# First four units on the unnormed operand, in an eight-core hybrid conv/attention kernel

## The chip, the cores and the metric

The kernel runs on the 8 cores of one Trainium2 chip, as one program on all of them, each with its own share of the tokens and no exchange between cores. The metric is the device time of the slowest core, in microseconds (us).

Names of engines: TensorE (PE in the profile, its weight loads PEld), VectorE (DVE), ScalarE (ACT), GpSimd (POOL), and SyncE (SP), whose queue issues nearly all transfers.

## The reference, cut to what matters

Two layers over 512 latent tokens (an 8 x 64 grid) and 256 context tokens, width 1024. The change touches the first steps of layer 0:

```python
def rmsnorm(x, g):
    inv = lax.rsqrt(jnp.mean(x * x, axis=-1, keepdims=True) + RMS_EPS)
    return (x * inv) * g

sh1, sc1, gt1, sh2, sc2, gt2 = split(silu(c) @ ada_w[i] + ada_b[i], 6)   # for the latent tokens
csh1, csc1, ...              = split(silu(c_ctx) @ ada_w[i] + ada_b[i], 6)  # for the context
h = rmsnorm(x, norm1_g[i]) * (1.0 + sc1) + sh1        # ctx the same with csh1, csc1
b_gate, c_gate, v = jnp.split(h @ conv_in_w, 3, axis=-1)
y = (b_gate * depthwise_conv(c_gate * v, conv_w)) @ conv_out_w
x = x + gt1 * y
x = x + gt2 * (square(relu((rmsnorm(x, norm2_g[i]) * (1 + sc2) + sh2) @ w1)) @ w2)
```

Layer 1 has neighbourhood attention in place of the convolution; the output is rmsnorm(x, final_g) of the latent tokens. All is float32.

## The kernel before

**Layout.** Channels lie on the 128 partitions in 8 tiles (k = 0 to 7), tokens along the free axis. A core has 8 rows of 25 grid columns (its 8, their window and one more on each side for the convolution: 200) and all 256 context tokens, 456 columns (`TOKH`); after the convolution 440 (`TOK`). The first part of a token tile has one set of shift and scale, the context part another, so most steps on a tile are two instructions, for 200 and 256 columns.

**Precision.** Each product is made of three float32r products: activations are split into a high and a low part (h_hi `HH`, h_lo `HL`), weights too (w_hi `WH` by ScalarE, w_lo `WL` by VectorE, 4 buffers of each), and a result is w_hi h_hi + w_lo h_hi + w_hi h_lo.

**Units.** The weights come in units of 512 KB. A unit is one output tile of 128 channels: 8 tiles times 3 products, 24 matmuls, collected in one PSUM bank. Units 0 to 23 are the convolution's input (in turns c gate, v, b gate of one channel tile), 24 to 31 its output, then the MLP. From unit 4 on, TensorE makes one unit after the other (`narrow_units`, its matmul is line 727). ScalarE's `split_hi` and VectorE's `split_lo` of unit u + 3 are done in the turn of unit u, and between them VectorE makes the `ada` products (line 1135): the shifts, scales and gates that are needed later are made on VectorE as row sums of `ada_w` tiles (`ada_tiles`) times rows of silu(c), 128 in all, handed out over the units by `ada_per_unit`. Each engine runs its instructions in the order in which the program has them; what one waits for, it waits for with all that stands behind it.

**The start** is different: shift and scale of layer 0's first norm (`ADA_PE`, 16 tiles, the `ada_pe` transfers, a pair for each k) are made on TensorE. For each k: `terms(k)` (32 small matmuls, line 610), ScalarE's copy `ada_parts` (line 935), `sums(k)` (4 matmuls, line 619), VectorE's two small steps (lines 1188, 1191), and then h of tile k: VectorE's `normed` = x * scale * inverse (line 1200), ScalarE's h_hi = `normed` + shift (line 940), VectorE's h_lo (line 1204). The inverse root comes before all that: squares by ScalarE (line 906), added by VectorE (line 1168), mean squares on TensorE (lines 676, 680), root, reciprocal, and rows of the inverse over all partitions on TensorE (line 690). Units 0 to 3 are made side by side, tile by tile as h arrives, in an order written out by hand (`START_STEPS`: "hi" is w_hi times h_hi and h_lo, "lo" is w_lo times h_hi, "warm" are filler matmuls on ones, line 662). `START_LOADS` is the order of the transfers at the start. The silu rows that VectorE's ada products need are made by TensorE (line 600) and copied by ScalarE (line 927).

**The next norms** (n = 1, 2) already work on an operand that is not normed: h_hi and h_lo are made of x * scale without the inverse (lines 922, 1219), the shift stands in two more columns behind the tokens (lines 1228, 1230), and the results in PSUM are multiplied by the rows of the inverse, `INV`, when they are read (line 1242); the two last columns then give what the shift adds.

Of the kernel before, what the change touches and what calls it, by code (L numbers as in the profile page):

```python
# [72 lines left out]
START_STEPS = [("warm", 2), ("hi", 0, (0,)), ("hi", 0, (1,)), ("lo", 0, (0,)), ("terms", 1), ("warm", 1), ("sums", 1),  # L73
# [66 lines left out]
ADA_START = 2  # L140
# [63 lines left out]
def bank_plan():  # L204
# [14 lines left out]
    for ev in EVENTS:  # L219
        what = ev[0]  # L220
        if what == "start":
            use(("silu", 0), "act", 0)
            use(("silu", 1), "act", 1)
            use(("silu", 2), "act", 2)
            use(("silu", 3), "act", 3)
# [1415 lines left out]
```

## Time and profile before

| | us |
|---|---|
| device time, three runs | 710.11, 711.62, 711.5 (median 711.5) |
| the profiled execution's own time | 711.94 |
| its span on the slowest core (core 2) | 710.2 |
| spans of the eight cores | 707.5 to 710.2 |
| TensorE busy | 694.0 (98%) |
| VectorE busy | 456.5 (64%) |
| ScalarE busy | 271.1 (38%) |
| GpSimd busy | 63.1 (9%) |
| moved by DMA | 156.61 MB, 221 GB/s in the mean |

The shares are averages over stages. The start ends where TensorE's rows go from line 634 (units 0 to 3) to line 727 (unit 4), at 59.09 us. A row of the trace gives start and length of an instruction (or of a run of like ones); in brackets stands how long its engine was idle ahead of it, and what ended that. A matmul's length holds its way through the array, so that matmuls overlap: their distance from start to start is the price of one.

### The profile page before, as it was taken

What the parts mean: (1) busy time and instruction counts of PE and PEld (TensorE: products, weight loads), DVE (VectorE), ACT (ScalarE), POOL (GpSimd) and SP (SyncE); (2) the same over time, 40 slices, a digit from 0 to 9 for tenths busy, and PEclk for the clock granted to TensorE, in tenths of its full rate; (3) what the DMA queues carried; (4) which work ended last, traced back from release to release, by engine and by line L of the source; (5) the groups of instructions that cost most, each with busy time, mean ns of one, the idle gap of its engine ahead of it and who ended that gap; (6) DMA issues with size and microseconds to landing.
All of it is one profiled execution on the core that took longest, in us unless ns stands there. A gap on an engine that the chain in (4) does not pass through costs nothing.

```text
span 710.2 us, 9797 instructions; the slowest of 8 cores (707.5 to 710.2 us)
## 1 busy us (share of the span) xinstructions
PE 694.0 (98%) x3678; PEld 587.0 (83%) x3678; DVE 456.5 (64%) x784; ACT 271.1 (38%) x457; POOL 63.1 (9%) x54
## 2 busy tenths in 40 slices
PE   5999999999999999999999999999999999999996
PEld 3688899999999999999999999999999689754333
DVE  4467999999968898669955897575642445430002
ACT  5423242334537521652145423564323534312111
POOL 0000100103003200220012100220020000000000
PEclk9799999999999999999999999999999999999998
DMA  8998687978536587358867899734259865899970
GB/s 241 335 310 255 198 240 209 304 209 258 170 90 194 164 241 232 119 178 237 228 188 222 241 325 312 195 117 131 89 161 336 234 219 148 249 325 334 323 251 15
DMA packets 42958, 156.61 MB, mean 221 GB/s; under 512 B 4768, under 2 KB 5152, under 8 KB 42784
## 3 DMA queue, kind: packets, MB, share of 16 engines
q1 hardware_dynamic: 42768, 155.24, 71.3%
q0 software_dynamic: 144, 0.75, 0.4%
q8 instruction: 29, 0.48, 0.3%
q14 instruction: 17, 0.14, 0.1%
HBM read 155.71 MB, written 0.26 MB: 220 GB/s over the span
## 4 chain that ended last, share of the span: by engine, by line
PE 91%; DMA 4%; DVE 3%; issue 1%; SPq 0%; ACT 0%; DVEq 0%; ACTq 0%
PE ps L727 66%; PE ps L766 10%; PE ps L748 5%; DMA ada_tiles<-adas 3%; PE ps L772 2%; DMA ada_pe<-adas 2%; PE ps L634 1%; DVE ada_products L1135 1%; PE ps L840 1%; PE ps L610 1%; PE ps L824 1%; PE ps L662 1%; PE ps L668 1%; PE ps L690 1%; DVE w_lo L1121 1%
## 5 line engine op out<-in xcount | busy, mean ns | idle before, releaser
L727 PE MATMUL ps<-h_hi,w_hi 128*128 128x442 f32 (+1 forms) x480 | 175.5, 368 | 1.4 <-DVE w_lo L1121 1.4
L727 PE MATMUL ps<-h_hi,w_lo 128*128 128x442 f32 (+1 forms) x480 | 174.4, 366 | 0.0
L727 PE MATMUL ps<-h_lo,w_hi 128*128 128x442 f32 (+1 forms) x480 | 174.0, 365 | 0.0
L1135 DVE CUSTOM_DVE_ANT_0 ada_products<-ada_tiles,silu_rows 128x1024 f32<-128x1024 f32 x128 | 165.9, 1296 | 5.2 <-DMA ada_tiles<-adas 2.3
L897 ACT ACTIVATE w_hi<-raw_own 128x1024 fp32r<-128x1024 f32 x105 | 109.7, 1051 | 116.6 <-PE ps L727 108.5
L1121 DVE TENSOR_TENSOR w_lo<-raw_own,w_hi 128x1024 fp32r<-128x1024 f32 x105 | 130.4, 1244 | 10.6 <-ACT w_hi L897 10.2
L727 PE MATMUL ps<-g_hi,w_hi 128*128 128x440 f32 x320 | 116.2, 363 | 0.0
L727 PE MATMUL ps<-g_hi,w_lo 128*128 128x440 f32 x320 | 116.1, 363 | 0.0
L727 PE MATMUL ps<-g_lo,w_hi 128*128 128x440 f32 x320 | 115.7, 362 | 0.0
L727 PEld LDWEIGHTS ps<-h_hi,w_hi 128*128 128x128 f32 x480 | 90.4, 189 | 10.2 <-issue 3.1
L727 PEld LDWEIGHTS ps<-h_lo,w_hi 128*128 128x128 f32 x480 | 90.6, 189 | 7.2
L727 PEld LDWEIGHTS ps<-h_hi,w_lo 128*128 128x128 f32 x480 | 90.5, 189 | 6.9 <-issue 0.2
L727 PEld LDWEIGHTS ps<-g_hi,w_hi 128*128 128x128 f32 x320 | 60.2, 188 | 4.0
L727 PEld LDWEIGHTS ps<-g_lo,w_hi 128*128 128x128 f32 x320 | 60.1, 188 | 4.2
L564 POOL TENSOR_TENSOR g_lo<-relu,g_hi 128x440 fp32r<-128x440 f32 x32 | 40.5, 1266 | 257.2 <-ACT relu L978 257.2
L727 PEld LDWEIGHTS ps<-g_hi,w_lo 128*128 128x128 f32 x320 | 60.0, 188 | 3.8
L1242 DVE TENSOR_TENSOR scaled_by_inverse<-ps,inv_rows 128x442 f32<-128x442 f32 x32 | 19.8, 618 | 60.6 <-PE ps L727 60.6
L974 ACT ACTIVATE relu<-scaled_by_inverse 128x184 f32<-128x184 f32 x64 | 27.2, 472 | 67.7 <-DVE scaled_by_inverse L1242 67.7
L1381 DVE TENSOR_TENSOR normed_queries<-ps,ada 128x256 f32<-128x256 f32 x4 | 1.7, 424 | 70.2 <-PE ps L772 70.2
L1285 DVE SCALAR_TENSOR_TENSOR x_kept<-ps,ada,x_kept 128x184 f32<-128x184 f32 x80 | 32.1, 441 | 15.2 <-PE ps L727 12.9
L1242 DVE TENSOR_TENSOR scaled_rows<-ps,inv_rows 128x442 f32<-128x442 f32 x16 | 9.7, 618 | 30.2 <-PE ps L727 22.6
L559 POOL TENSOR_TENSOR g_lo<-conv_g,g_hi 128x440 fp32r<-128x440 f32 x8 | 11.3, 1414 | 150.7 <-ACT g_hi L948 150.7
(187 smaller groups left out, 669.0 us busy)
## 6 DMA issues: line engine op xcount, KB each, us to landing
raw_own<-wts SPq DMA_DIRECT2D x120, 512.0 KB, 5.6
ada_tiles<-adas SPq DMA_DIRECT2D x80, 512.0 KB, 5.3
ada_pe<-adas SPq DMA_DIRECT2D x16, 512.0 KB, 18.4
raw_w<-wts SPq DMA_DIRECT2D x14, 512.0 KB, 14.0
raw_h<-wts SPq DMA_DIRECT2D x14, 512.0 KB, 15.2
raw_ada<-wts SPq DMA_DIRECT2D x12, 512.0 KB, 10.1
raw_g<-wts SPq DMA_DIRECT2D x9, 512.0 KB, 13.7
raw_x<-wts SPq DMA_DIRECT2D x9, 512.0 KB, 17.6
```

The source lines that it names most:

```text
L559: pool.tensor_tensor(GL[:, t, :], GF[:, t % 2, :], GH[:, t, :].bitcast(F32), ALU.subtract).then_inc(g_lo, 1)
L564: pool.tensor_tensor(GL[:, s, :], AA[:, s % 2, :], GH[:, s, :].bitcast(F32), ALU.subtract).then_inc(g_lo, 1)
L727: mm = pe.matmul(dst[:, 0:tok], narrow(split, u)[:, k, :], act_[:, k, 0:tok], start=(k == 0 and pass_ == 0), stop=(k == KT - 1 and pass_ = ...
L748: mm = pe.matmul(bank(("v", 4 * half + c))[:, 0:TOK + 2], wide(split, u)[:, kk, c * P:(c + 1) * P], h[:, k, 0:TOK + 2], start=(k == 0 and ...
L766: mm = pe.matmul(dst[kk * NQ:(kk + 1) * NQ, :], queries[:, k0 + kk, :], raw[:, kk, :], start=first, stop=last)
L772: mm = pe.matmul(dst[:, j * NQ:(j + 1) * NQ], src(j), STACK, start=True, stop=True, skip_group_check=True)
L897: act.activation(WH[:, u % SPLITS, :], RAWS[PLACE_OF[u][0]][:, :], ACT.Copy).then_inc(hi_done, 1)
L974: ins = act.activation(RR[:, s % 2, a:b], RV[:, s % 2, a:b], ACT.Relu, bias=RV[:, s % 2, TOK + cond:TOK + cond + 1])
L1121: dve.tensor_tensor(*lo_parts(u)).then_inc(lo_done, 1)
L1135: dve.tensor_tensor_reduce(JUNK[:, :], AR[:, n % ADA_SLOTS, :], CB[:, cond, :], 1.0, 0.0, ALU.mult, ALU.add, ACC[:, cond, tile:tile + 1]). ...
L1242: dve.tensor_tensor(dst, src[:, 0:TOK + 2], INV[:, :], ALU.mult).then_inc(dve_free, 1)
L1285: ins = dve.scalar_tensor_tensor(X[:, k, a:b], y[:, a:b], ADA[:, 0, cond, gate + k:gate + k + 1], X[:, k, a:b], ALU.mult, ALU.add)
```

## The change

Units 0 to 3 no longer wait for the inverse root.

- In the start, h_hi and h_lo of tile k are made of x * (1 + scale) * g alone, and two columns behind the 456 hold the shift of the latent and of the context tokens. Products of units 0 to 3 have 458 columns.
- Squares, root and inverse are done among the first tiles (`SQUARES_AT`, `ADDED_AT`; steps "ms" and "inv").
- Behind the products of units 0 to 3, each tile is made again in the same place, normed and shifted as before, for units 4 to 23 (`normed_lo`, `normed_hi`): tiles 0 to 4 in the turns of tiles 3 to 7 (`NORMED_AT`), tiles 5 to 7 in the turns of units 0 and 1 (`NORMED_WITH`). Unit 4 waits for them tile by tile.
- Results of units 0 to 3 are multiplied by the rows of the inverse into a buffer `TV` by VectorE, and read from there, the shift's column added.
- The fillers are taken out, the order of the steps and of the transfers at the start is another; the ada products begin at 0 done in the start in place of 2, with one more in unit 1 and one more in the last unit of the convolution's output.

```diff
-START_LOADS = [("pair", 0), ("unit", 0), ("unit", 1), ("pair", 1), ("unit", 2), ("pair", 2), ("unit", 3)]
+START_LOADS = [("pair", 0), ("x", 0), ("unit", 0), ("pair", 1), ("unit", 1), ("x", 1), ("pair", 2), ("x", 2), ("unit", 2),
+               ("x", 3), ("unit", 3)]
 START_LOADS += [("pair", k) for k in range(3, KT)]
-START_STEPS = [("warm", 2), ("hi", 0, (0,)), ("hi", 0, (1,)), ("lo", 0, (0,)), ("terms", 1), ("warm", 1), ("sums", 1),
-               ("warm", 1), ("terms", 2), ("hi", 1, (0, 1)), ("sums", 2), ("lo", 1, (0,)), ("lo", 0, (1,)), ("lo", 1, (1,)), ("hi", 0, (2,)), ("hi", 1, (2,)), ("terms", 3),
...
+START_STEPS = [("terms", 0), ("sums", 0), ("silu", 0), ("silu", 1), ("hi", 0, (0,)), ("terms", 1), ("lo", 0, (0,)),
+               ("sums", 1), ("silu", 2), ("silu", 3), ("hi", 0, (1,)), ("hi", 1, (0,)), ("lo", 1, (0,)), ("lo", 0, (1,)),
+               ("hi", 1, (1,)), ("lo", 1, (1,)), ("terms", 2), ("sums", 2), ("hi", 2, (0, 1)), ("lo", 2, (0, 1)),
+               ("hi", 0, (2,)), ("hi", 1, (2,)), ("hi", 2, (2,)), ("lo", 0, (2,)), ("lo", 1, (2,)), ("lo", 2, (2,)), ("ms", 0),
+               ("hi", 0, (3,)), ("hi", 1, (3,)), ("hi", 2, (3,)), ("terms", 3), ("lo", 0, (3,)), ("lo", 1, (3,)),
+               ("lo", 2, (3,)), ("sums", 3), ("inv", 0), ("hi", 3, (0, 1, 2, 3)), ("terms", 4), ("lo", 3, (0, 1)),
+               ("sums", 4), ("lo", 3, (2, 3)), ("terms", 5), ("hi", 4, (0, 1)), ("sums", 5), ("hi", 4, (2, 3)), ("lo", 4),
...
+SQUARES_AT = {0: (0, 1), 1: (2, 3), 2: (4, 5, 6, 7)}
+ADDED_AT = {0: (1,), 1: (2, 3), 2: (4, 5, 6)}
+NORMED_AT = {3: (0,), 4: (1,), 5: (2,), 6: (3,), 7: (4,)}
+NORMED_WITH = {0: (5,), 1: (6, 7)}
...
-ADA_START = 2
+ADA_START = 0
-        return (1, 1, 2, 2)[u]
+        return (1, 2, 2, 2)[u]
...
-        return (2, 2, 2, 1, 1, 1, 1, 0)[u - U_CONV_OUT]
+        return (2, 2, 2, 1, 1, 1, 1, 1)[u - U_CONV_OUT]
...
 # ScalarE
+            def normed_hi(k):
+                act.wait_ge(t_done, 2 * k + 2)
+                if k < KT - 1:
+                    act.wait_ge(tile_used, k + 1)
+                else:
+                    act.wait_ge(units_done, FIRST)
+                for cond, (a, b) in enumerate(((0, LH), (LH, TOKH))):
+                    ins = act.activation(HH[:, k, a:b], T1[:, k % 2, a:b], ACT.Identity, bias=ADA[:, 0, cond, k:k + 1])
+                ins.then_inc(hh2_done, 1)
             def first_norm():
-                root(0, TWH, TT)
                 for k in range(KT):
                     act.wait_ge(ada_mm, k + 1)
                     act.activation(PARTS[:, k % 2, :], bank(("ada", k))[:, 0:2 * P], ACT.Copy).then_inc(parts_set, 1)
-                    if k == 0:
-                        split_hi(0)
-                    for cond, (a, b) in enumerate(((0, LH), (LH, TOKH))):
-                        act.wait_ge(t_done, 2 * k + cond + 1)
-                        ins = act.activation(HH[:, k, a:b], T1[:, k % 2, a:b], ACT.Identity, bias=ADA[:, 0, cond, k:k + 1])
-                    ins.then_inc(hh_done, 1)
+                    act.wait_ge(first_set, k + 1)
+                    for cond, (a, b) in enumerate(((0, LH), (LH, TOKH))):
+                        ins = act.activation(HH[:, k, a:b], XH[:, k, a:b], ACT.Copy, scale=AM[:, 0, cond, k:k + 1])
+                    ins.then_inc(hh_done, 1)
+                    if k == 0:
+                        silu_rows(0)
+                        silu_rows(1)
                     if k < FIRST - 1:
-                        split_hi(k + 1)
+                        split_hi(k)
+                    if k == 1:
+                        silu_rows(2)
+                        silu_rows(3)
+                    for square_k in SQUARES_AT.get(k, ()):
+                        square(0, square_k, XH[:, square_k, :], TOKH, (xh_in[square_k // 2], 16))
+                    if k == FIRST - 2:
+                        root(0, TWH, TT)
+                        split_hi(FIRST - 1)
+                    if k == 3:
+                        act.wait_ge(inv_done, 1)
+                        act.activation(INV[:, 0:TOKH], bank(("inv", 0))[:, 0:TOKH], ACT.Copy).then_inc(act_free, 1)
+                    for tile in NORMED_AT.get(k, ()):
+                        normed_hi(tile)
...
 # VectorE
+            def normed_lo(k):
+                dve.wait_ge(*freed(("inv", 0)))
...
+                for cond, a, b in first_parts:
+                    dve.scalar_tensor_tensor(T1[:, k % 2, a:b], XH[:, k, a:b], AM[:, 0, cond, k:k + 1],
+                                             INV[:, a:b], ALU.mult, ALU.mult).then_inc(t_done, 1)
+                dve.wait_ge(hh2_done, k + 1)
...
+                for cond, a, b in first_parts:
+                    ins = dve.scalar_tensor_tensor(HL[:, k, a:b], T1[:, k % 2, a:b], ADA[:, 0, cond, k:k + 1],
+                                                   HH[:, k, a:b].bitcast(F32), ALU.add, ALU.subtract)
+                ins.then_inc(hl2_done, 1)
             def first_norm():
...
+                    dve.wait_ge(hh_done, k + 1)
+                    for cond, a, b in first_parts:
+                        dve.scalar_tensor_tensor(HL[:, k, a:b], XH[:, k, a:b], AM[:, 0, cond, k:k + 1],
+                                                 HH[:, k, a:b].bitcast(F32), ALU.mult, ALU.subtract)
...
+                    if k < FIRST - 1:
                         split_lo(k)
-                    for op in {KT - 2: (0,), KT - 1: (1,)}.get(k, ()):
-                        ada_product(op)
+                    for square_k in ADDED_AT.get(k, ()):
+                        add_square(0, square_k, TOKH)
+                    if k == FIRST - 2:
+                        inverse(0, TWH, TT)
+                        split_lo(FIRST - 1)
+                    for tile in NORMED_AT.get(k, ()):
+                        normed_lo(tile)
...
             def unit(u):
+                if u < FIRST:
+                    dve.wait_ge(units_done, u + 1)
+                    dve.tensor_tensor(TV[u % 2][:, :], bank(("unit", u))[:, 0:TOKH + 2], INV[:, :], ALU.mult).then_inc(dve_free, 1)
                 if u < U_CONV_OUT and (u % 3 == 1 or u == U_CONV_OUT - 1):
                     conv(u)
...
                     split_lo(u + FIRST)
                 elif u > FIRST:
                     split_lo(split_next(u))
+                for tile in NORMED_WITH.get(u, ()):
+                    normed_lo(tile)
                 for op in ada_order(u):
                     ada_product(op)
...
 # TensorE
-                    narrow_units([u], HH, HL, TOKH)
+                    narrow_units([u], HH, HL, TOKH, (hh2_done, hl2_done, 0) if u == FIRST else None)
```

ScalarE's `unit(u)` has `normed_hi` of the same tiles at its end. The transfer of `x` (four parts of two tiles), which stood ahead of all pairs, is now among `START_LOADS`; the table of constants moves behind unit 4 and the first two `ada_tiles`.

## Rows read from the trace of the kernel before

**Rows 1.** The cores: span of the slowest core, mean granted TensorE clock.
```profile
core 2: 710.2 us, clock 0.989
```

**Rows 2.** Windows: busy time of PE, PEld, DVE, ACT, POOL, granted clock, DMA share, GB/s.
```profile
20.00:25.00 5.00, 5.00 (x12) 2.83 (x12) 3.17 (x7) 1.85 (x3) 0.00 (x0) 0.50 0.98 321
...
170.00:200.00 30.00, 30.00 (x151) 28.14 (x150) 29.57 (x54) 14.35 (x25) 4.19 (x1) 1.00 0.68 206
```

**Rows 3.** The chain of waits in order of time: start, length, what.
```profile
2.12 0.43 SPq L469
...
4.33 11.80 DMA ada_pe<-adas
```

**Rows 4.** TensorE's waits from 59 to 710 us: total, times, longest.
```profile
PE ps L727 <- DVE w_lo L1121: 1.4, 2, 1.1
```

**Rows 5.** Timeline from 56 to 81 us, ScalarE, VectorE and TensorE: start, length, instruction.
```profile
56.44 1.06 ACT L897 ACTIVATE w_hi<-raw_own 128x1024 fp32r<-128x1024 f32 x1 [1.69 <-PE ps L634]
...
61.16 1.23 DVE L1135 CUSTOM_DVE_ANT_0 ada_products<-ada_tiles,silu_rows 128x1024 f32<-128x1024 f32 x1 [2.33 <-DMA ada_tiles<-adas]
...
72.43 2.16 DVE L1135 CUSTOM_DVE_ANT_0 ada_products<-ada_tiles,silu_rows 128x1024 f32<-128x1024 f32 x1
...
79.38 1.22 DVE L1121 TENSOR_TENSOR w_lo<-raw_own,w_hi 128x1024 fp32r<-128x1024 f32 x1
...
80.75 0.45 PE L727 MATMUL ps<-h_hi,w_hi 128*128 128x456 f32 x1 [1.09 <-DVE w_lo L1121]
```

**Rows 6.** Timeline of TensorE, tiles 4 to 7 of the start.
```profile
42.52 1.08 PE L610 MATMUL ps<-ada_pe,silu_c 128*32 128x128 f32 x32
...
44.45 0.50 PE L619 MATMUL ps<-pick,ada_parts 128*128 128x2 f32 x4
...
50.35 1.08 PE L610 MATMUL ps<-ada_pe,silu_c 128*32 128x128 f32 x32
```

**Rows 7.** Transfers: second `x` part's landing; the 16 `ada_pe` issues, and their landings.
```profile
x_with_neighbours<-xh SPq DMA_DIRECT2D x1, 456.0 KB, 6.9
...
L515 SPq DMA_DIRECT2D ada_pe<-adas x16: 532/896/4815, 3.5 to 24.2; - x16
...
DMA to landing us min/median/max: 10.3/18.4/23.0
```

**Rows 8.** Timeline of ScalarE and VectorE, tiles 4 and 5 of the start.
```profile
43.66 0.38 ACT L935 ACTIVATE ada_parts<-ps 128x256 f32<-128x256 f32 x1 [0.67 <-PE ps L610]
46.01 0.90 ACT L940 ACTIVATE h_hi<-normed,ada 128x200 fp32r<-128x200 f32 x2 [1.96 <-DVE normed L1200]
...
41.08 0.17 DVE L1188 TENSOR_TENSOR ada<-ps,params 128x4 f32<-128x4 f32 x1 [0.84 <-PE ps L619]
41.28 0.23 DVE L1191 TENSOR_SCALAR scale_terms<-ada,params 128x2 f32<-128x2 f32 x1
41.64 0.81 DVE L1200 SCALAR_TENSOR_TENSOR normed<-x_with_neighbours,scale_terms,ps 128x200 f32<-128x200 f32 x2
43.03 0.82 DVE L1204 SCALAR_TENSOR_TENSOR h_lo<-normed,ada,h_hi 128x200 fp32r<-128x200 f32 x2 [0.58 <-ACT h_hi L940]
```

**Rows 9.** Timeline of TensorE, the first 25 us.
```profile
6.05 6.67 PE L600 MATMUL ps<-silu_diagonals,ones 128*128 128x512 f32 x8 [6.05 <-DVE silu_diagonals L1436]
...
14.27 0.94 PE L680 MATMUL ps<-ones,squares 128*114 128x1 f32 x8
16.17 1.94 PE L610 MATMUL ps<-ada_pe,silu_c 128*32 128x128 f32 x32 [0.96 <-DMA ada_pe<-adas]
...
19.88 0.87 PE L619 MATMUL ps<-pick,ada_parts 128*128 128x2 f32 x4
20.62 3.76 PE L662 MATMUL ps<-ones 128*128 128x512 f32 x4
```

**Rows 10.** Lines 1230 and 1242: count, shortest/median/longest ns, first and last start.
```profile
L1230 DVE TENSOR_TENSOR h_lo<-ada,h_hi x2: 175/176/177, 198.1 to 476.9; 128x16 fp32r<-128x16 f32 x2
...
L1242 DVE TENSOR_TENSOR scaled_rows<-ps,inv_rows x16: 606/619/620, 531.8 to 612.9; 128x442 f32<-128x442 f32 x16
```

More of the change, by code:

```diff
@@ L87 @@
     assert made == [(k, u) for k in range(KT) for u in range(FIRST)]
+LAST_USE = [max(n for n, step in enumerate(START_STEPS) if step[0] in ("hi", "lo") and step[1] == k) for k in range(KT)]
+assert LAST_USE == sorted(LAST_USE)
+SQUARES_AT = {0: (0, 1), 1: (2, 3), 2: (4, 5, 6, 7)}
+ADDED_AT = {0: (1,), 1: (2, 3), 2: (4, 5, 6)}
+NORMED_AT = {3: (0,), 4: (1,), 5: (2,), 6: (3,), 7: (4,)}
+NORMED_WITH = {0: (5,), 1: (6, 7)}
 def mlp1_units():
@@ L221, in bank_plan @@
         if what == "start":
[L222 to L225, printed above, removed]
+            for b in range(4):
+                use(("silu", b), "act", b)
             use(("ms", 0), "act", 6)
+            use(("inv", 0), "act", 7)
             for k in range(KT):
                 use(("ada", k), "dve", 4 + k % 2)
-            use(("inv", 0), "dve", 7)
             for u in range(FIRST):
-                use(("unit", u), "act" if u % 3 == 0 else "dve", among=6)
+                use(("unit", u), "dve", among=6)
         elif what == "norm":
@@ L282, in build @@
     o_h = o_x + KT * TOK
-    o_g = o_h + 2 * KT * TOKH
+    o_g = o_h + 2 * KT * (TOKH + 2)
     o_w = o_g + 2 * KT * TOK
@@ L515, in _ @@
                         sp.dma_start(ADP[j][:, :, :], adas[ADA_PE[j]].rearrange("p (k n) -> p k n", k=KT)).then_inc(adp_in[k], 16)
+                elif what == "x":
+                    sp.dma_start(XH[:, 2 * k:2 * k + 2, :], xh[:, 2 * k:2 * k + 2, :]).then_inc(xh_in[k], 16)
                 else:
                     load(k)
+            load(FIRST)
+            ada_load(0)
+            ada_load(1)
             sp.dma_start(CO[:, P:NCONST], consts[:, P:NCONST]).then_inc(tables_in, 16)
-            load(FIRST)
-            for n in range(ADA_START // 2):
-                ada_load(n)
-            units, tiles = FIRST + 1, ADA_START // 2
+            units, tiles = FIRST + 1, 2
             for u in range(UNITS):
@@ L621, in sums, with products @@
                     mm.then_inc(sums_mm, 1)
-                for b in range(4):
-                    silu_rows(b)
-                mean_squares(0)
-                terms(0)
-                inverse_rows(0)
-                sums(0)
-                dsts = [claim(("unit", u)) for u in range(FIRST)]
-                def products(k, split, act_, us):
+                dsts = {}
+                def products(step, k, split, act_, us, ends_tile):
                     for u in us:
+                        if u not in dsts:
+                            dsts[u] = claim(("unit", u))
                         last = k == KT - 1 and split is WL
-                        mm = pe.matmul(dsts[u][:, 0:TOKH], narrow(split, u)[:, k, :], act_[:, k, :],
+                        mm = pe.matmul(dsts[u][:, 0:TOKH + 2], narrow(split, u)[:, k, :], act_[:, k, :],
                                        start=(k == 0 and split is WH and act_ is HH), stop=last)
@@ L656, in start @@
                             wait_split(pe, u)
-                        products(k, WL, HH, us)
-            def warm_up(times, b):
-                for _ in range(times):
-                    pe.matmul(PS[:, b, :], ONES[:, :], free(ONES[:, 0:1], [[0, 4], [1, P]]), start=True, stop=True,
-                              skip_group_check=True)
+                        products(step, k, WL, HH, us, True)
             def keep_busy(times, b):
@@ L1006, in unit @@
                     split_hi(split_next(u))
+                for tile in NORMED_WITH.get(u, ()):
+                    normed_hi(tile)
                 if u == U_V + 5:
@@ L1318, in unit @@
                     split_lo(split_next(u))
+                for tile in NORMED_WITH.get(u, ()):
+                    normed_lo(tile)
                 for op in ada_order(u):
```

132 lines of the change are left out of this document (81 added, 51 removed), and 6 rows, old and new, of the table START_STEPS.

## The prediction

> **What bounds the kernel now.** I read the cores first: the slowest takes 710.2 us [rows 1] of the profiled execution's 711.94, which is 0.4 above the median of the runs, 711.5. Next the windows [rows 2]: from 170 to 200 us TensorE is busy for all of the time and VectorE for 29.57 of 30 us, so behind the start both are full up to the first norm. The chain of waits [rows 3] has 11.8 us on the transfer of the first `ada_pe` pair, and from there TensorE nearly without a break; after the start and ahead of the first norm TensorE waits for VectorE's `w_lo` alone, 1.4 us in all [rows 4]. What the change does must therefore show by the time unit 8 starts, 80.75 us: from there TensorE runs on, and a later start of unit 8 moves the end one for one.
>
> Up to there I use two marks [rows 5]. The first is the last product of unit 0, after which ScalarE can split unit 4 (it starts at 56.44). The second is VectorE's `w_lo` of unit 8, which ends at 80.60 and releases TensorE. The way to the first mark has the landing of the first pair, at 16.1, as an early link, and from about 30 us on TensorE's own queue at 3.92 us per tile (`terms` 5 at 42.52, `terms` 7 at 50.35, two tiles apart) [rows 6]. Transfers allow little better: the last of the 16 is issued at 24.2 and lands 23.0 later, at 47.3 [rows 7], 3 us ahead of its use.
>
> **The change, part by part. (a) The first pair** stands behind 0.2 MB in place of 2.0, so it is complete with 1.2 MB. In the old order 1.1 MB had landed with the second `x` part, at 2.12 + 6.9 = 9.0 [rows 3, 7]. I take 10.0 for the pair (8.5 to 11).
>
> **(b) Tiles 0 to 2.** Now the order written out for ScalarE decides. In each turn it does `parts`, h_hi, copies of silu rows or squares, and a weight split, and TensorE's `terms` of the next tile stand behind products that need that split. Prices: `parts` 0.38, h_hi 0.90, VectorE's two small steps 0.43 (41.08 to 41.51) [rows 8]; weight split 1.06, `w_lo` 1.22 (1.15 to the next instruction) [rows 5]. TensorE is slow at first: eight silu passes took 6.67, 0.85 each from start to start, though the clock column is at 1.00 there, and `terms` took 1.94 against 1.08 later, `sums` 0.87 against 0.50 [rows 6, 9]. The walk, each time an end:
> Tile 0: terms 11.9, parts 12.4, sums 13.3, h_hi 14.7. TensorE makes two silu rows by 16.7, ScalarE copies them and splits unit 0 by 18.3; two products and terms 1 end at 21.0.
> Tile 1: sums 22.4, h_hi 23.7, split of unit 1 24.7, two more silu rows and their copies 26.4; TensorE's nine products and terms 2 end at 28.6.
> Tile 2: sums 29.5, h_hi 30.9, split of unit 2 31.9; then four squares, the last two of which wait for VectorE's adds behind h_lo and `w_lo`: 34.9. Mean squares (two groups of 0.9), root, and only then the split of unit 3: 37.9. TensorE's six products (0.207 each) and terms 3 stand behind that split: with parts and sums 41.3.
> This has TensorE slow until 25 us, as it was before. Were it fast from the first instruction, the same walk gives 36.8; slow until 45, 47.3.
>
> **(c) Tiles 3 to 7.** ScalarE does `parts`, h_hi and then `normed_hi` of an older tile. The last waits for VectorE's `normed`, which stands behind h_lo, which waits for h_hi; and the next `parts` stands behind `normed_hi`, though its `terms` are long done. So all of it is one line per tile: small steps 0.43, h_hi 0.90, h_lo 0.82 with its two columns (0 to 0.18 by L1230 [rows 10]; I take 0.1), `normed` 0.82, `normed_hi` 0.90, parts 0.38, sums 0.50. The sum is 4.85, with handoffs 4.95, against 3.92 now [rows 6, 8]. The new steps have the shapes and operands of the old h_hi, h_lo and `normed`, so these rows price them. Four turns, the first with the inverse rows in it, are 20.0: sums 7 at 61.3. Small steps, h_hi, h_lo and a few products later unit 0 is done, at 64.3, where it was 56.4: **+7.9**. Bounds: +1.9 (TensorE fast, pair at 8.5) and +13.9 (slow until 45).
>
> **(d) From unit 0's end to `w_lo` of unit 8.** Before: 56.4 to 80.6, 24.2 us, with 2.33 of VectorE's waiting for a transfer in it [rows 5]. After the change VectorE's queue there holds: the rest of tile 4's second h_lo, 2.0; four multiplications by the inverse, 0.60 each (0.62 by L1242 [rows 10], less overlap), 2.4; five `w_lo`, 5.75; tiles 5, 6 and 7, each `normed` 0.76, ScalarE's turn about 1.05, h_lo 0.76, 7.7; nine ada products at 1.24, 11.2, where eight stood before (two done early now come later, one of them ahead of unit 8), and 0.95 for the one that took 2.16 in place of 1.22 [rows 5]; gates, taps and memsets 4.2. The sum is 34.3: **+10.1**. None of it is hidden: VectorE has nothing else to wait for there, and TensorE stands behind the same queue. Unit 4 must wait for tile 6 until 12.3 us after unit 0's end, while TensorE is there after 7.6: it stops for about 4.7 us, which is part of the 10.1.
>
> **(e) Clock.** The granted clock was at 0.50 from 16 to 25 us, after pauses of TensorE of 0.7 and 1.0, and came back after nine busy us, 3.8 of them the four filler passes [rows 2, 9]. The stop in unit 4 can bring the slow level back. Unit 5 would then cost 24 x (0.385 - 0.207) = 4.3 more, of which 1.9 is hidden, since unit 8 waits for `w_lo` anyway. Bounds 0 and 4.7 (half of the nine us); I take **+2.0**. The Trainium skill, "TensorE: Matmul & The Clock Gate", Part 1, has the throttled clock as the default, which only activity releases; it speaks against taking fillers out. By it alone, slow for all of the tiles up to 45 us and after the stop, the sum would be 13.9 + 10.1 + 4.7 = 28.7, an estimate; at the full pace throughout it would be 3.4 + 10.1 = 13.5.
>
> **(f) The rest.** One ada product now stands just ahead of the first norm, where VectorE is full [rows 2]: 0 to 1.2, I take **+0.4**. Two more columns in 456 for 96 products: 0.1. The fillers leave TensorE's queue, but in (b) TensorE's waits for ScalarE stand in their place: nothing; if those waits were gone, it would be a gain of at least 3.8. Loads of units 4 to 9 and the first `adas` tiles land from 48 us, ahead of their use after 64: nothing (it was 2.33, in (d)). The table of constants, moved back, is waited for first at the norm near 200 us, and the moved buffer of scaled rows is used from 531.8 on [rows 10]: nothing.
>
> Sum: 7.9 + 10.1 + 2.0 + 0.5 = 20.5 on 711.9, 732.4; less the 0.4 to the median, **732**. This case's own range, from 1.9 + 10.1 to 13.9 + 10.1 + 4.7 + 1.3, is 724 to 742.
>
> **Rivals.** (i) ScalarE's line doesn't bind and only landings do: terms 7 at 47.4, unit 0's end 5.3 later (6.05 now, less most of `normed`), 52.7, so -3.7, with (d) 718. For it: transfers are the only thing now within 3 us of TensorE. Against: the order of ScalarE's queue. 0.10. (ii) The slow level lasts through tiles 3 to 7: a tile then takes 1.94 + 0.87 + 12 x 0.385 = 7.4 of TensorE, more than 4.95, four times: +9.8, some 742. For it: without fillers TensorE is busy for 3.8 of 4.95. Against: at the slow level it would be busy throughout, as it was when the clock came back. This is how the clock page's rule would show. 0.08. (iii) Faster: landings set the start (-3.7) and the work of (d) falls into VectorE's idle time; it decides from where less than 3.7 of the 10.1 is left, and all hidden the end is near 708. For it: VectorE idles 0.84 ahead of tile 4's small steps, and more per tile later [rows 8]. Against: the four multiplications and tiles 5 to 7 can't be done before the units which they serve or read are done, and behind these VectorE is full. 0.04. (iv) Gain and loss cancel: 0.02.
>
> **How the numbers follow.** The likeliest case has 0.76. The range 717 to 744 takes in (i), (ii) and the bounds of the unknown costs. A measurement of this kernel tells about 0.2%, 1.4 us, from no change. Faster 0.04, same 0.02, slower 0.94.
>
> **What would show it.** Right, if the first `terms` start near 10 us; if `sums` of tiles 3 to 7 stand 4.95 apart, with `parts` directly behind `normed_hi` on ScalarE; if unit 0 ends near 64; if TensorE stops for 4 to 5 us inside unit 4 and again ahead of unit 8; if unit 8 starts near 100, and nothing differs after it. Wrong, if a tile's turn takes 3.9, if unit 4 runs through, or if the clock stays at 1.00 (then 730 or less).

## The result, and the profile after

The changed kernel is slower: 1.0367 times the time before, 95% interval 1.0305 to 1.043. Of its four runs (733.79, 791.53, 739.93, 825.14 us) the two long ones had the cores of one die at a lower clock and are left out of the ratio, as are such runs of the experiments. On 711.5 us the ratio gives 737.6, where 732 was predicted. The profiled execution took 733.79 with a span of 731.7 on its slowest core, 21.5 above the span before [rows 1]; 20.5 was predicted. In the run of 739.93, which is not the profiled one, six cores have spans of 729.8 to 731.9, as in the profiled one; core 2 (737.8) and core 7 (734.3), at clock 0.975, are longer, and what they spent that on is not known.

The cores, the slowest one:

```profile
core 2: 731.7 us, clock 0.982
```

The chain of waits, its first long pieces (start, length, what). The first pair lands at 9.2, where it landed at 16.1 [rows 3], and `terms` of tile 0 start at once:

```profile
2.10 7.06 DMA ada_pe<-adas
9.29 1.97 PE ps L623 x32
```

What TensorE waited for longest, the kernel over (total, times, longest). Before, between the start and the first norm, it had waited for `w_lo` alone [rows 4]. Now there are two stops for `normed_hi` (line 947, ScalarE's high part of a tile made again) inside unit 4, five waits for `parts` and three for the split of a weight (line 906):

```profile
PE ps L623 <- DMA ada_pe<-adas: 9.3, 1, 9.3
PE ps L736 <- ACT h_hi L947: 5.0, 2, 4.1
PE ps L632 <- ACT ada_parts L955: 3.9, 5, 1.2
PE ps L643 <- ACT w_hi L906: 3.5, 3, 1.6
PE ps L736 <- issue: 1.8, 2, 1.1
...
PE ps L736 <- DVE w_lo L1159: 1.0, 1, 1.0
```

The timeline of tiles 5 and 6 of the start, ScalarE and VectorE, the rows that answer to [rows 8]. Ahead of `normed_hi` (line 947) ScalarE waits 1.76 us for VectorE's `normed`, and `parts` (line 955) has no bracket: it stands directly behind `normed_hi`. The small steps (line 1241) are 4.92 apart:

```profile
52.21 0.86 ACT L947 ACTIVATE h_hi<-normed,ada 128x200 fp32r<-128x200 f32 x2 [1.76 <-DVE normed L1226]
52.98 0.36 ACT L955 ACTIVATE ada_parts<-ps 128x256 f32<-128x256 f32 x1
54.03 0.17 DVE L1241 TENSOR_TENSOR ada<-ps,params 128x4 f32<-128x4 f32 x1
...
57.12 0.86 ACT L947 ACTIVATE h_hi<-normed,ada 128x200 fp32r<-128x200 f32 x2 [1.76 <-DVE normed L1226]
57.89 0.36 ACT L955 ACTIVATE ada_parts<-ps 128x256 f32<-128x256 f32 x1
58.95 0.17 DVE L1241 TENSOR_TENSOR ada<-ps,params 128x4 f32<-128x4 f32 x1
```

The timeline of TensorE: the products of unit 3 behind their split, `terms` 3 at 1.94 in place of 1.08 [rows 6], the two stops in unit 4, the start of unit 8 (80.75 before [rows 5]), and the pair ahead of the first norm, which has a pause that was not there before:

```profile
36.97 0.75 PE L643 MATMUL ps<-h_hi,w_hi 128*128 128x458 f32 x1 [1.30 <-ACT w_hi L906]
...
39.55 1.94 PE L623 MATMUL ps<-ada_pe,silu_c 128*32 128x128 f32 x32
...
78.71 0.75 PE L736 MATMUL ps<-h_hi,w_hi 128*128 128x456 f32 x1 [4.08 <-ACT h_hi L947]
...
81.19 0.75 PE L736 MATMUL ps<-h_hi,w_hi 128*128 128x456 f32 x1 [0.88 <-ACT h_hi L947]
...
100.86 0.44 PE L736 MATMUL ps<-h_hi,w_hi 128*128 128x456 f32 x1 [0.96 <-DVE w_lo L1159]
...
220.44 0.65 PE L736 MATMUL ps<-h_hi,w_hi 128*128 128x442 f32 x2 [1.05 <-issue]
```

The windows (columns as in [rows 2]; the clock is the third number from the end). It is at 1.00 up to 25 us, is low for parts of the time between 29 and 43, is whole again, and falls once more behind the stop in unit 4:

```profile
20.00:25.00 5.00, 4.47 (x17) 2.60 (x17) 3.20 (x8) 3.72 (x7) 0.00 (x0) 1.00 1.03 327
25.00:30.00 5.00, 2.70 (x41) 1.78 (x39) 2.19 (x8) 2.44 (x5) 0.00 (x0) 0.94 1.02 330
30.00:35.00 5.00, 5.00 (x24) 4.51 (x24) 2.82 (x4) 1.87 (x4) 0.00 (x0) 0.72 1.00 329
35.00:40.00 5.00, 3.70 (x24) 2.83 (x27) 2.04 (x3) 1.21 (x2) 0.00 (x0) 0.62 1.02 339
40.00:45.00 5.00, 4.53 (x44) 3.78 (x37) 0.61 (x4) 1.50 (x4) 0.00 (x0) 0.69 1.00 348
45.00:50.00 5.00, 5.00 (x68) 3.55 (x72) 2.76 (x10) 1.84 (x6) 0.00 (x0) 1.00 0.99 314
...
80.00:85.00 5.00, 4.12 (x11) 3.10 (x11) 3.92 (x9) 3.33 (x5) 0.00 (x0) 0.50 0.15 16
85.00:90.00 5.00, 5.00 (x21) 4.44 (x20) 4.81 (x8) 0.00 (x0) 0.00 (x0) 0.76 0.64 211
```

### The profile page after: what moved, and what is told of

Read it like the earlier page. It is cut to its first block, busy times and chain, and to the rows that moved or that the text cites. A ratio compares the mean times of both kernels' runs of the same rounds, so it can differ in the third digit from the quotient of the medians.

```text
span 731.7 us, 9908 instructions; the slowest of 8 cores (729.1 to 731.7 us)
## 1 busy us (share of the span) xinstructions
PE 697.5 (95%) x3670; PEld 587.2 (80%) x3670; DVE 465.5 (64%) x821; ACT 278.2 (38%) x476; POOL 62.7 (9%) x54
## 4 chain that ended last, share of the span: by engine, by line
PE 89%; DVE 5%; issue 2%; ACT 2%; DMA 1%; SPq 0%; DVEq 0%; ACTq 0%
PE ps L736 64%; PE ps L775 10%; PE ps L757 5%; PE ps L781 2%; PE ps L643 2%; DVE ada_products L1173 1%; DMA ada_pe<-adas 1%; PE ps L623 1%; PE ps L849 1%; DVE w_lo L1159 1%; DVE normed L1226 1%; PE ps L833 1%; PE ps L632 1%; ACT h_hi L947 1%; PE ps L677 1%
```

## The experiments

The theory is that of the prediction: ScalarE's order sets the start, one line through VectorE and ScalarE sets the turns, and VectorE's queue sets unit 8. The rival theories are that the transfers or TensorE's clock do it. One core of one execution is a poor ruler for the start: in the profile after, tile 3's small step starts at 41.71 on one core and at 44.02 on another. So each profile is cut at four marks that every core has, and the table gives the median over the eight cores of each stretch, worked out from the traces: to VectorE's small step of tile 3; from there to that of tile 7 (four turns); to ScalarE's split of unit 4; to the start of `w_lo` of unit 8; and from there to the end. On one core the five add up to the span.

| kernel | to tile 3 | four turns | to split 4 | to `w_lo` 8 | behind | span |
|---|---|---|---|---|---|---|
| before | 35.94 | 16.50 | 3.60 | 22.00 | 630.62 | 708.25 |
| after | 43.23 | 20.50 | 3.85 | 31.72 | 631.42 | 730.75 |
| e1 no rework of 0 to 4 | 43.16 | 16.78 | 3.17 | 30.89 | 631.77 | 725.95 |
| e2 no rework of 5 to 7 | 44.12 | 20.49 | 3.86 | 23.91 | 632.95 | 725.35 |
| e3 interleaved | 44.20 | 16.64 | 3.09 | 31.25 | 632.73 | 727.40 |
| e4 fillers back | 40.92 | 21.28 | 3.86 | 31.71 | 632.49 | 730.25 |
| e5 split first | 40.26 | 21.57 | 3.86 | 31.72 | 631.87 | 729.65 |
| e6 best order | 40.19 | 17.61 | 3.09 | 27.62 | 631.46 | 719.95 |
| e9 e6, no rework | 39.97 | 17.85 | 3.16 | 23.44 | 631.51 | 715.85 |
| e10 e6, product moved | 40.25 | 17.65 | 3.09 | 27.62 | 631.43 | 719.85 |
| e11 e6, fillers | 39.53 | 17.18 | 3.09 | 27.64 | 631.53 | 719.15 |
| e7 before, no fillers | 37.85 | 16.51 | 3.61 | 20.51 | 630.87 | 709.40 |
| e8 before, early tile | 35.66 | 16.50 | 3.61 | 20.50 | 630.89 | 707.25 |

The fourth stretch is the most even one: in after it lies between 31.71 and 31.73 on all eight cores.

**e1: the tiles of the turns not made again.**

```diff
-NORMED_AT = {3: (0,), 4: (1,), 5: (2,), 6: (3,), 7: (4,)}
+NORMED_AT = {}
...
```

> The changed kernel, but tiles 0 to 4 are not made again normed (units 4 to 23 read them unnormed: part of the computation is left out). In the changed kernel VectorE's first small step is at 43.4 us for tile 3 and at 63.9 for tile 7, 5.1 us a tile, and unit 8 starts at 100.9. Theory of the queue order (the next tile's parts stand behind normed_hi on ScalarE): the turn falls to TensorE's own 3.9 to 4.0, tile 7 at 59.3, unit 8 near 94.5 (4.6 earlier, and 2.0 for the rest of tile 4 that no longer stands behind unit 0's end). Rival, transfers or TensorE's clock set the turn: it stays near 5 us and unit 8 gains only the 2.0.

Measured: 730.1 us, one run (kernel before 711.74). The four turns fall from 20.50 to 16.78, which is what before takes, 16.50. So the second `normed`, `normed_hi` and h_lo of a tile, in line with the next `parts`, are the turns' excess, all but 0.3 us of it. Unit 8 starts between 94.2 and 98.7 over the cores, where 94.5 was expected; tile 3 comes between 42.0 and 46.5 in this execution.

**e2: tiles 5 to 7 not made again.**

```diff
-NORMED_WITH = {0: (5,), 1: (6, 7)}
+NORMED_WITH = {}
...
```

> The changed kernel, but tiles 5 to 7 are not made again normed behind units 0 and 1 (units 4 to 23 read them unnormed: part of the computation is left out). Theory of VectorE's queue: the stretch from unit 0's end to w_lo of unit 8 falls from 33.7 us by three times 2.5, to 26.2; unit 4 runs without a stop, the granted clock stays at 1.00 there, unit 8 starts near 93.4. Rival, the four multiplications by the inverse and the ada products are what costs: the stretch loses less than 3 us.

Measured: 728.48 us, one run. The stretch to `w_lo` 8 falls by 7.8, from 31.72 to 23.91, where the prediction had priced the three tiles at 7.7. Unit 4 starts with the pause of 0.77 that it has in after too (70.67 there) and runs through. But the span falls by 5.4 alone: in this execution tile 3 comes 0.9 later, and 1.5 more goes behind unit 8. To see how, look at unit 8 in the timeline of e2's slowest core, and at the clock behind it in its windows:

```profile
72.70 0.45 PE L740 MATMUL ps<-h_hi,w_hi 128*128 128x456 f32 x1 [0.77 <-issue]
...
95.10 0.57 PE L740 MATMUL ps<-h_hi,w_hi 128*128 128x456 f32 x1 [2.23 <-DVE w_lo L1164]
```

```profile
90.00:95.00 5.00, 2.87 (x14) 2.25 (x12) 4.81 (x12) 3.01 (x4) 0.00 (x0) 1.00 0.75 238
95.00:100.00 5.00, 4.90 (x16) 4.37 (x17) 4.89 (x8) 1.52 (x2) 1.04 (x1) 0.66 0.91 267
```

TensorE, no longer held in unit 4, waits 2.23 for `w_lo` 8 in one piece, and behind that wait the clock is 0.66 in the mean from 95 to 100. "Behind" is 1.5 longer than in after, on median; on all eight cores of e2 the clock of the 8 us behind unit 8's start is 0.79 to 0.81, on all eight of after it is 1.00, behind waits of 0.96 to 1.74.

**e3: the same work in another order.** For tiles 4 to 7 VectorE does `normed` of the older tile ahead of h_lo of the new one, while ScalarE makes its h_hi.

```diff
+                    if k > 3:
+                        normed_x(*NORMED_AT[k])      # normed alone
                     dve.wait_ge(first_set, k + 1)
                     dve.wait_ge(hh_done, k + 1)
...
-                        normed_lo(tile)
+                        (normed_lo if k == 3 else normed_rest)(tile)
```

> The changed kernel with one reordering, nothing left out: in the turns of tiles 4 to 7 VectorE makes normed of the older tile while ScalarE makes h_hi of the new one, ahead of h_lo. Theory of the queue order: ScalarE finds normed ready behind h_hi, the turn falls to TensorE's 3.9 to 4.0, tile 7's small step comes at about 59.5, unit 8 near 96. Rival, the total work of VectorE or ScalarE per tile sets the turn (VectorE is busy for 2.9 of each 5 us): it stays near 5 us.

Measured: 731.64 us, one run. The timeline of VectorE on its slowest core: `normed` (1226) fills the time in which h_lo (1258) waits for ScalarE, and this turn is 3.42; the next is 4.16, and the last 3.42, where 4.92 to 4.97 stood:

```profile
51.15 0.17 DVE L1246 TENSOR_TENSOR ada<-ps,params 128x4 f32<-128x4 f32 x1 [0.84 <-PE ps L632]
...
51.61 0.82 DVE L1226 SCALAR_TENSOR_TENSOR normed<-x_with_neighbours,scale_terms,inv_rows 128x200 f32<-128x200 f32 x2
52.57 0.82 DVE L1258 SCALAR_TENSOR_TENSOR h_lo<-x_with_neighbours,scale_terms,h_hi 128x200 fp32r<-128x200 f32 x2
...
54.57 0.17 DVE L1246 TENSOR_TENSOR ada<-ps,params 128x4 f32<-128x4 f32 x1 [0.38 <-PE ps L632]
```

The four turns are 16.64, that of e1, with all the work in them. What cost 4 us was the order and not the work; rows that price an instruction don't say this, the idle time between them does. Tile 3 comes 1.0 later in this execution. Of the 3.9 won, 1.3 goes again behind unit 8: on six of the cores its wait is now 2.19 to 2.46, and the clock behind it 0.79.

**e4: three groups of filler passes back**, behind the first two silu groups, behind `sums` 2, and behind the mean squares.

```diff
-START_STEPS = [..., ("silu", 0), ("silu", 1), ...
+START_STEPS = [..., ("silu", 0), ("silu", 1), ("warm", 1), ...
```

> The changed kernel with three filler matmul calls in TensorE's pauses of the first three tiles (behind the first two silu rows, behind sums 2, behind the mean squares). Theory of the clock: the granted clock, at 0.50 from 29.7 to 32.6 and from 36.6 to 43.1 in the changed kernel, stays at 1.00; terms 3 take 1.08 in place of 1.94 and the nine products around them 0.21 each in place of 0.385, so tile 3's small step comes at 40.5 to 41 in place of 43.4, and all behind it 2.5 to 3 earlier. Rival, fillers change nothing there, because the waits for ScalarE set all of it: 43.4 stays.

Measured: 733.91 us, one run. Tile 3 comes 2.3 earlier, but the end is the same within 0.5: 0.8 goes in the turns and 1.1 behind unit 8, whose wait is 2.2 or more on six cores. On six cores the clock is low in the third turn, which then takes 5.7 in place of 4.92. The fillers don't keep the clock up for good: on two cores (2 and 4) it doesn't fall before tile 3 but falls in the turns, and on the others they shorten its fall ahead of tile 3. The windows of e4's slowest core, to be held against those of after from 30 to 45:

```profile
30.00:35.00 5.00, 4.44 (x28) 3.61 (x26) 3.49 (x7) 2.54 (x5) 0.00 (x0) 1.00 0.97 315
35.00:40.00 5.00, 5.00 (x38) 3.15 (x41) 2.03 (x3) 1.21 (x2) 0.00 (x0) 0.66 1.03 338
40.00:45.00 5.00, 4.53 (x39) 3.45 (x31) 2.09 (x8) 1.97 (x5) 0.00 (x0) 1.00 1.00 333
```

**e5: the split of unit 3 ahead of the squares**, with its products and `terms` 3 ahead of the mean squares.

```diff
+                    if k == FIRST - 2:
+                        split_hi(FIRST - 1)
...
                         root(0, TWH, TT)
-                        split_hi(FIRST - 1)
...
```

> The changed kernel, nothing left out: in tile 2's turn ScalarE splits unit 3 ahead of the four squares and of the root, VectorE its low part ahead of the inverse, and TensorE makes unit 3's first products and terms 3 ahead of the mean squares. Theory of the queue order: the split no longer stands behind the mean squares, TensorE has no pause at 35 to 37 us, its clock stays up, and tile 3's small step comes at about 39 to 40 in place of 43.4; all behind it 3.5 to 4.4 earlier. Rival, the landing of pair 3 at about 33 and of unit 3 at about 30 sets it: a gain of under 1.5.

Measured: 735.44 us, one run. Tile 3 comes 3.0 earlier: the place of that split, with the moves that go with it, is worth that. The turns give 1.1 of it back: the first takes 6.5 to 7.0 on all eight cores, with the clock low in it, where after had 5.64 with the clock at 1.00. On the slowest core the turns give back 3.6, its clock at 0.66 from 40 to 45 and again from 50 to 60. The span is 1.1 shorter only.

**e6: all three orders together**: e3, e5, and in units 0 and 1 each `normed` of tiles 5 to 7 early and its h_lo late, with other work between.

```diff
...
+                if u == 0:
+                    normed_x(5)
                 if u < FIRST:
                     split_lo(u + FIRST)
+                if u == 0:
+                    normed_x(6)
+                    normed_rest(5)
+                if u == 1:
+                    normed_rest(6)
+                    normed_x(7)
...
```

> The changed kernel, nothing left out, with the orders of e3 and e5 together, and behind the start VectorE makes normed of tiles 5 and 6 ahead of the low parts that wait for ScalarE, so that ScalarE's turns are hidden. Theory of the queue order with VectorE's work behind it: tile 3 at 39 to 40, 3.9 a tile, unit 0's end near 58, then about 29.5 to w_lo of unit 8, unit 8 near 87, span near 717: still 6 to 7 us behind the kernel before, because about 5 us more of VectorE's work stands behind the start, where it has no idle time. Rival, the order alone made the loss: unit 8 at 81 or earlier, span 710 or less.

Measured: 724.55 us in the median of four runs, ratio to before 1.0188 (1.0172 to 1.0204). Order takes back half of the loss: 3.0 in the start, 2.9 in the turns, 0.8 behind them, 4.1 ahead of `w_lo` 8. It was expected to give some 5 us more; 1.0 of that is the first turn, 6.5 to 6.9 here, again with the clock low in it, so that four turns are 17.61 and not the 16.64 of e3.

**e7: the kernel before without its fillers.**

```diff
-START_STEPS = [("warm", 2), ("hi", 0, (0,)), ..., ("terms", 1), ("warm", 1), ("sums", 1), ("warm", 1), ...
+START_STEPS = [("hi", 0, (0,)), ..., ("terms", 1), ("sums", 1), ...
```

> The kernel before with its four filler calls taken out, the one part of the change alone. Theory of the clock: TensorE stays at the slow level past 25.6 us, its first products and terms take twice as long, and the end of unit 0 (56.4) moves 1 to 4 us later; 711 becomes 712 to 715. Rival, fillers only filled waits and the landing of the pairs sets the start: no change within 0.2%. A second rival: they stood in the way of terms, 1 to 2 us faster.

Measured: 713.43 us, ratio 1.002 (1.0009 to 1.0031). Tile 3 comes 1.9 later. On its slowest core the clock is low to 40 us, where it was back before 30. Some 1.5 of the delay costs nothing: the transfer on which VectorE waited 2.33 [rows 5] is there by then, and the stretch to `w_lo` 8 falls from 22.00 to 20.51.

```profile
20.00:25.00 5.00, 2.61 (x14) 2.26 (x14) 2.35 (x7) 2.82 (x5) 0.00 (x0) 0.84 0.94 311
25.00:30.00 5.00, 4.49 (x60) 3.25 (x63) 1.21 (x3) 0.38 (x1) 0.00 (x0) 0.68 1.04 343
30.00:35.00 5.00, 4.01 (x31) 3.20 (x24) 3.50 (x9) 2.12 (x4) 0.00 (x0) 0.66 0.97 330
35.00:40.00 5.00, 5.00 (x47) 3.84 (x45) 2.44 (x5) 2.23 (x4) 0.00 (x0) 0.65 1.02 329
```

**e8: the kernel before, second `ada` tile issued right behind the first.**

```diff
-            for n in range(ADA_START // 2):
+            for n in range(2):
                 ada_load(n)
-            units, tiles = FIRST + 1, ADA_START // 2
+            units, tiles = FIRST + 1, 2
```

> The kernel before with one transfer moved: the second ada tile is issued directly behind the first, ahead of the weights of units 5 to 9. In the kernel before VectorE waits 2.33 us for it at 58.8, and TensorE then waits 0.3 and 1.1 us for w_lo of units 5 and 8. Theory: these waits go, unit 8 starts near 79.4 and the time falls by 1.0 to 1.4 us (0.2%). Rival, VectorE's queue is late by more than that, or the weights now landing 1.6 us later are missed: no change.

Measured: 710.66 us, ratio 0.9987 (0.9978 to 0.9996). The wait is gone on every core, `w_lo` 8 comes 20.50 behind the split of unit 4, and TensorE doesn't wait for it on any of the eight. This is the only kernel of the study that is faster than before, by 0.9 us. Where VectorE's product had waited 2.33, it now follows `w_lo` at once, here on the slowest core:

```profile
61.34 1.21 DVE L1121 TENSOR_TENSOR w_lo<-raw_own,w_hi 128x1024 fp32r<-128x1024 f32 x1
62.47 1.22 DVE L1135 CUSTOM_DVE_ANT_0 ada_products<-ada_tiles,silu_rows 128x1024 f32<-128x1024 f32 x1
```

**e9: e6 with no tile made again.**

```diff
-NORMED_AT = {3: (0,), 4: (1,), 5: (2,), 6: (3,), 7: (4,)}
-NORMED_WITH = {0: (5, 6), 1: (7,)}
+NORMED_AT = {}
+NORMED_WITH = {}
...
```

> The order of e6_best_order with no tile made again normed, so units 4 to 23 multiply the un-normed operand: that part of the computation is left out. Theory (the late end is VectorE's own added work, of which the making again is a part and the multiplications by the inverse and the late start the rest): VectorE loses the 3.7 us of normed and of second h_lo pieces that stand behind unit 0's end and perhaps 1 us ahead of it; from unit 0's end to the w_lo of unit 8 it takes 25.3 us in place of 29.0, unit 8 starts near 87.4 in place of 92.1, and the span is near 717, still 6 to 7 above the kernel before, which is then the price of the start and of the four multiplications alone. Rival (the rework was the whole of it): unit 8 starts near 82 and the span is 711 to 712.

Measured: 720.86 us, ratio 1.012 (1.01 to 1.014). On the slowest core unit 8 starts at 87.50 (87.4 expected) and the span is 717.7 (717). So in the best order the rework costs 4.2, all of it ahead of `w_lo` 8. Against e8, which waits for nothing there, that stretch is still 2.9 longer; the four multiplications by the inverse and one ada product more ahead of unit 8 are the new work in it. And of the 7.6 by which the span is above that of before, 4.0 lie ahead of tile 3, where nothing is made again.

**e10: e6 with the ada product of unit 31 in unit 23.**

```diff
-        return 1 if u < U_CONV_OUT - 1 else 0
+        return 1
...
-        return (2, 2, 2, 1, 1, 1, 1, 1)[u - U_CONV_OUT]
+        return (2, 2, 2, 1, 1, 1, 1, 0)[u - U_CONV_OUT]
```

> The order of e6_best_order, and the one ada product that the change put into unit 31, just ahead of the first norm, goes to unit 23 instead; nothing is left out. Theory (the pause of TensorE ahead of the norm, 1.05 us in the changed kernel and 0.36 in e6, is the new wait of that one product; between units 8 and 24 VectorE has about 3 us of idle time): the shift columns come ahead of the pair again, the pause is gone, nothing comes in its place, and behind the start of unit 8 the span is 629.5 as in the kernel before: 0.2 to 0.7 us less than e6. Rival (VectorE is the bound wherever the product stands): the pause comes back elsewhere, and the time is that of e6 within 0.2 us.

Measured: 724.11 us, ratio 1.0172 (1.0155 to 1.0189), the time of e6. The rival holds as to the time, and the pause doesn't even move: it stays ahead of the norm, 0.84 on the slowest core, with the product gone from in front of it. The timeline of VectorE's cast of the shift columns and of TensorE's pair, which starts when the columns are there:

```profile
210.06 0.17 DVE L1288 CAST h_hi<-ada 128x16 fp32r<-128x16 f32 x1
...
210.54 0.65 PE L736 MATMUL ps<-h_hi,w_hi 128*128 128x442 f32 x2 [0.84 <-issue]
```

Before, the cast stood at 197.92 and the pair at 198.65 without a pause: VectorE was 0.7 us ahead. One product more between unit 8 and the norm, wherever it stands, is 1.24 of VectorE's time.

**e11: e6 with e4's fillers.**

```diff
-START_STEPS = [..., ("silu", 1), ("hi", 0, (0,)), ...
+START_STEPS = [..., ("silu", 1), ("warm", 1), ("hi", 0, (0,)), ...
```

> The order of e6_best_order with one group of filler passes behind the first two silu groups, one behind the sums of tile 2 and one behind the last product of unit 2 ahead of unit 3's; nothing is left out. Theory (the pauses of TensorE at the start let the clock fall, and all behind it is VectorE's queue): the small step of tile 3 comes near 38 on the cores in place of 39.4 to 42.4, that of tile 7 near 55.5 to 56.5 in place of 57 to 60, unit 8 near 90 and the span near 719.5, ratio 1.015 to 1.017. Rival (ScalarE's order sets the start whatever the clock): tile 3 stays at 39 to 40 on the fastest cores, only the spread between cores shrinks, and the span is that of e6 within 1 us.

Measured: 722.62 us, ratio 1.0145 (1.0128 to 1.0162), the best that was found with the change in. Tile 3 comes 0.7 earlier than in e6, not 2. That order and fillers go after the same pauses would fit this, but is not shown. The interval lies just below that of e6, by 0.1% at the nearest ends, and overlaps that of e10.

## Why the prediction was right, and where not

The direction was right, and so was the mechanism of (c) and (d). That 732 stands close to the profiled execution's 733.79 is luck in part: on core 2 four misses nearly cancel, as (b) and (c) came 2.7 later, (d) 0.6 shorter, (e) 2.0 smaller, (f) 0.9 larger. The 737.6 of the ratio lies 5.6 above it; half of the 6 us of the longer run is in that.

**(a)** The pair lands at 9.2 and `terms` start at 9.29, inside 8.5 to 11.

**(b)** The step that failed by its size. The walk has tile 3's small step at 41.3, "slow until 25 us, as it was before"; it started at 43.42, though the pair had landed 0.8 earlier than taken. Between the small steps of tiles 0 and 3 the walk has 28.0 us (13.3 to 41.3); on core 2 it was 30.65, and over the cores 29.9 to 31.1. Before, it had been 15.53 (20.80 to 36.33 on core 2): tile 0 now comes 8 us earlier, but silu rows, squares and mean squares, which had stood ahead of it, stand among the tiles. ScalarE's queue did what the walk says: `terms` 3 stand behind the split of unit 3, which stands behind squares and root; moved ahead of them (e5) it gives back 3.0.

On core 2 the slow level came at another time than in the walk. TensorE was at 1.00 up to 25 us. Behind its waits of 1.52 for h_hi (TensorE was busy for 2.70 of the 5 us around it) and of 1.30 for the split it fell to 0.5, and six products and `terms` 3, in line ahead of tile 3, ran at that pace (1.94 in place of 1.08). But that is not why the walk was short, as another core of the same execution shows. On core 6 matmuls ran at the slow pace until about 26.6 and at the full one from there, nearly as the walk has it, and the stretch took 30.70 all the same. The timeline of TensorE's `terms` 1 and 3 and of VectorE's small steps of tiles 0 and 3, first of core 2, then of core 6:

```profile
12.77 0.16 DVE L1241 TENSOR_TENSOR ada<-ps,params 128x4 f32<-128x4 f32 x1 [5.64 <-PE ps L632]
18.35 1.08 PE L623 MATMUL ps<-ada_pe,silu_c 128*32 128x128 f32 x32
39.55 1.94 PE L623 MATMUL ps<-ada_pe,silu_c 128*32 128x128 f32 x32
43.42 0.17 DVE L1241 TENSOR_TENSOR ada<-ps,params 128x4 f32<-128x4 f32 x1 [5.25 <-PE ps L632]
```

```profile
11.98 0.17 DVE L1241 TENSOR_TENSOR ada<-ps,params 128x4 f32<-128x4 f32 x1 [5.57 <-PE ps L632]
18.26 1.93 PE L623 MATMUL ps<-ada_pe,silu_c 128*32 128x128 f32 x32
40.40 1.08 PE L623 MATMUL ps<-ada_pe,silu_c 128*32 128x128 f32 x32
42.68 0.17 DVE L1241 TENSOR_TENSOR ada<-ps,params 128x4 f32<-128x4 f32 x1 [2.52 <-PE ps L632]
```

On core 6 the walk is short in every turn, by 0.7 from tile 0 to 1, 1.4 from 1 to 2 and 0.6 from 2 to 3; which of its prices or handoffs are to blame stays open. How long the slow level lasts does count: in e4 the stretch takes 27.4 to 28.7, and 27.4 on the two cores whose clock doesn't fall in it. At tile 3 the fillers are worth 2.3 (e4) and 1.9 us (e7), on either kernel. "The fillers leave TensorE's queue: nothing" was thus wrong too: they cost time in the queue, and bought more than that, though e4 lost it again by the end.

The Trainium skill, "TensorE: Matmul & The Clock Gate", Part 1, which has throttled as the default and activity as what releases it, was weighed as speaking against the change. The trace agrees with its direction on core 2: TensorE was busy for 15.9 of the 20 us from 25 to 45, where it had been for 19.9 before, and the clock was 0.62 and 0.69 from 35 to 45, where it had been 1.00. On core 6 it stayed at 1.00 there, with TensorE busy for 3.45 us from 35 to 40.

**(c)** Right. Four turns are 20.5, of which the first, with the inverse in it, 5.64 and the others 4.92 to 4.97, where 20.0 and 4.95 stood. e1 and e3 show that the line through `normed` and `normed_hi` makes them. Unit 0's end, 64.3 in the forecast, came at 67.0, all but 0.6 of the difference from (b).

**(d)** Right: 33.7 us from unit 0's end to the end of `w_lo` 8, which starts at 99.50 and takes 1.22; the sum had 34.3 (its items add up to 34.2). Its largest item that could be tried alone, tiles 5 to 7 at 7.7, measured 7.8 (e2). Several items came a little smaller, such as the product beside GpSimd, 1.92 in place of 2.16; new is an idle time of 0.52 ahead of the product at 98.35. "None of it is hidden" holds for the work, not for its order: e6 does the same work in 4.1 less.

**(e)** The term of 2.0 came out as nothing. The slow level did come back behind the stop in unit 4, which was 4.08 and 0.88 where 4.7 was said. But unit 8 stood waiting for `w_lo` anyway. By the rows of after, unit 4's last three products and 72 more, at 0.207 each behind 81.19, would have ended near 96.7, 4.1 ahead of 100.86; 0.96 of that is left as a wait, and the rest is the slow clock, hidden. The prediction took 1.9 of room, but its own figures left more: from 12.3 to 34.3 are 22.0, of which 78 products at 0.207 take 16.1 and the wait for tile 7, as measured, 0.88. "730 or less" at a clock of 1.00 falls with it. The clock is paid where the wait ahead of unit 8 is longer: 1.1 to 1.5 in e2 to e4.

**(f)** 0.5 was taken, 1.4 came: 630.84 us behind unit 8's start against 629.45. The pause of 1.05 ahead of the first norm is most of it; the rest has no row. Core 2 is the worst here: over the cores the median of this stretch is 630.0 against 629.2, and that of the pause 0.84. The product's bounds, 0 to 1.2, hold that median, but not core 2; its reason, VectorE full, was right, and e10 shows that no other place near it is better. "Nothing differs after it" was wrong by this.

**The rivals.** (i) fell: after the first pair TensorE waits for no transfer. (ii) came in part: in after the slow level lay ahead of tile 3 and not on the turns, but the first turn on all cores of e5 and e6 (6.5 to 7.0) and a second one of 6.9 on e5's slowest core are of the kind that it meant. (iii) and (iv) fell: nothing of (d) found idle time on VectorE.

What remains open: why the low clock falls and ends at different times on cores that run the same program; how much of the spread of tile 3 is due to that (2.3 us over the cores of after, of which tile 0 has 1.2 already, and 4.5 in e1); why the walk of (b) is short; and what two cores did in the run of 739.93.

## What to carry to other kernels

In this kernel, taking the norm off the critical path by computing on the un-normed operand didn't pay: the engine that had to make up for it, VectorE, had next to no idle time behind the start. Nor did it shorten the start: tile 0 comes 8 us earlier, but the work that stood ahead of it now stands between the tiles, and without the rework (e9) the change still loses 1.2%, over half of it ahead of tile 3. Price the added work by its place in each in-order queue and not by its length alone: the same instructions in another order took back half of the loss. And remove a wait only after asking where it will stand next: a wait that is shifted into one longer piece, as ahead of unit 8, can also cost the clock behind it.

## What the runs showed of the hardware

**The clock behind a wait.** Behind unit 8's wait the clock stayed at 1.00 on all eight cores of after (waits of 0.96 to 1.74) and fell to 0.79 to 0.81 over the next 8 us on all eight of e2 (2.20 to 2.24). In between the runs don't agree: behind 1.92 and 1.95 in e5 it fell, behind 2.04 to 2.06 on all cores of e9 it did not. At the start the clock column is no guide: a silu pass took 0.85 in after at 12.73 (four in 3.40), 0.49 at 20.41 (four in 1.96), with the column at 1.00 for both; on core 6 it is at 1.00 from 20 to 30 too, though products start 0.38 apart at 25.89 and 0.21 apart at 27.29.

**VectorE beside GpSimd.** In after the product that starts at 93.89 took 1.92, GpSimd's subtraction having run from 92.90 to 94.73: the product ends 1.1 behind GpSimd, its usual length of 1.22 all but spent after it. Where GpSimd works for 3.36 us from 190.68, the product beside it takes 4.38. The Trainium skill, "SBUF — State Buffer", section "Who interferes with whom", describes the ports that VectorE and GpSimd share as an exclusive lock, for which a VectorE instruction with two inputs in SBUF contends with a GpSimd instruction that reads SBUF; these rows agree.
